# Mixers of a decoder step: masked B·C products kept in PSUM, rows loaded ahead of values, and the skip term added on VectorE

### What is the reference?

```python
cum = jnp.cumsum(dtc * a, axis=2)
decay = jnp.exp(jnp.where(causal, seg, -jnp.inf))      # seg = cum_i - cum_j
cb = jnp.einsum('bcign,bcjgn->bcijg', cc, bc)
y_diag = jnp.einsum('bcijgr,bcjgrp->bcigrp', cb[..., None] * decay * dtc[:, :, None], xc)
...
y = y_diag + y_off
y = y + xs * d_skip[:, None]                           # the skip term
y = y * silu(z)                                        # then RMS-normed per group
```

### Which lines change?

- `cb` is no longer an SBUF tensor but a view of `misc_ps`; `mask_cb` masks it in place, and `mix` reads it from PSUM. `chunk_start(n)` waits for all four mixes of chunk n-1 in place of `mask_cb(n-1)`.
- `norm_sums(n)` writes to `off_ps` (chunk 7: `misc_ps`); `states(n, 0)` waits for `keep_norm(n-2)`.
- `skip_x` and `skipped` go. `add_skip` becomes four `scalar_tensor_tensor` of 128 x 128 per half, each x tile times its skip factor plus y from PSUM.
- SyncE: `load_rows(n + 2)` stands behind `load_chunk(n + 2)` and ahead of `load_v(n + 1)`. `load_chunk(n)` waits for `add_skip(n-2, 1)` in place of `skip_x(n-2)`.

```diff
-        grown_0, cb, xw = sb("ssd_grown0", ...), sb("ssd_cb", [P, 2, P]), ...
+        grown_0, _, xw = sb("ssd_grown0", ...), sb("ssd_gap", [P, 2, P]), ...
-        skipped, own = sb("ssd_skip", [P, KD, P]), sb("sa_own", [P, D])
-        sq = sb("ssd_sq", [P, KD, P])
+        sq, own = sb("ssd_sq", [P, KD, P]), sb("sa_own", [P, D])
+        cb = misc_ps[:, 2 * P:4 * P].rearrange("p (g t) -> p g t", g=2)
...
+        def norm_ps(n):
+            return off_ps if n + 1 < NC else misc_ps
...
-                    sp.wait_ge(skip_made, n - 1)
+                    sp.wait_ge(y_skipped, 2 * (n - 1))
...
-                if n >= 1 and n + 1 < NC:
-                    load_rows(n + 1)
...
                 if n + 2 < NC:
                     load_chunk(n + 2)
+                    load_rows(n + 2)
                 if n + 1 < NC:
                     load_v(n + 1)
...
             def norm_sums(n):
                 pe.wait_ge(sq_summed, 2 * (n + 1))
-                pe.wait_ge(btok_kept, min(n + 3, NC))
-                pe.wait_ge(cb_masked, min(n + 3, NC))
+                if n + 1 < NC:
+                    pe.wait_ge(state_summed, 2 * (n + 2))
+                else:
+                    pe.wait_ge(mix_made, 4 * NC)
...
             def states(n, g):
+                    if n >= 2:
+                        pe.wait_ge(norm_kept, n - 1)
...
             def chunk_start(n):
-                    pe.wait_ge(cb_masked, n)
-                if n >= 3:
-                    pe.wait_ge(norm_kept, n - 2)
+                    pe.wait_ge(mix_made, 4 * n)
...
-            def skip_x(n):
-                ...
-                    skip_x(n + 1)
...
             def mask_cb(n):
                 dve.wait_ge(btok_kept, n + 1)
-                if n:
-                    dve.wait_ge(mix_made, 4 * n)
-                dve.tensor_tensor(cb[:], misc_ps[:, 2 * P:4 * P]...,
+                dve.tensor_tensor(cb, cb, kit.c(C_UPPER, P)...
...
             def add_skip(n, g):
                 dve.wait_ge(in_made, 2 * n + g + 1)
-                dve.wait_ge(skip_made, n + 1)
-                dve.tensor_tensor(y_chunk(n, g), y_ps[g][:]..., skipped[:, 4 * g:4 * g + 4, :], ALU.add)
+                for f in range(4 * g, 4 * g + 4):
+                    op = dve.scalar_tensor_tensor(out=y_all[:, f, n * P:(n + 1) * P], in0=xbc[n % 2][:, f, :],
+                                                  scalar=skip[:, f:f + 1], in1=y_ps[g][:, f % 4 * P:(f % 4 + 1) * P],
+                                                  op0=ALU.mult, op1=ALU.add)
```

More of the change, by code:

```diff
@@ L1518, in mixers @@
         kT, q_diag = sb("sa_k", [P, KB, KP, NKEYS]), sb("sa_qdiag", [P, NPAIR, R])
-        grown_0, cb, xw = sb("ssd_grown0", [P, NH // 2, P]), sb("ssd_cb", [P, 2, P]), sb("ssd_xw", [P, D])
+        grown_0, _, xw = sb("ssd_grown0", [P, NH // 2, P]), sb("ssd_gap", [P, 2, P]), sb("ssd_xw", [P, D])
         mixm_even, xbc_even, mixm_odd = sb("ssd_m0", [P, NH, P]), sb("ssd_xbc0", [P, XBC_TILES, P]), sb("ssd_m1", [P, NH, P])
@@ L1537, in mixers @@
         (zeroed, x_turned, bcb_made, x_kept, xdt_made, xw_made, btok_kept, cb_masked,
-         seg_low, seg_exp, mix_made, in_made, grown_exp, grown_made, skip_made, y_skipped,
+         seg_low, seg_exp, mix_made, in_made, grown_exp, grown_made, y_skipped,
          state_made, state_decayed, state_summed, gated, squared, sq_summed, normed, norm_kept, stored) = (
@@ L1542, in mixers @@
                  "cbmasked", "seglow", "segexp", "mixdone", "indone", "grownexp", "growndone",
-                 "skipdone", "yskipped", "stdone", "stdecayed", "stsummed", "gated", "squared",
+                 "yskipped", "stdone", "stdecayed", "stsummed", "gated", "squared",
                  "sqsummed", "normsum", "normkept", "stored"))
@@ L1557, in mixers @@
         mixed.normed, mixed.norm_kept, mixed.v_used, mixed.owned, mixed.o_kept = normed, norm_kept, v_used, owned, o_kept
-        mixed.stored, mixed.skip_made, mixed.v_split, mixed.gathered = stored, skip_made, v_split, gathered
+        mixed.stored, mixed.v_split, mixed.gathered = stored, v_split, gathered
         mixed.t_ps = t_ps
@@ L1734, in norm_sums @@
                 pe.wait_ge(sq_summed, 2 * (n + 1))
-                pe.wait_ge(btok_kept, min(n + 3, NC))
-                pe.wait_ge(cb_masked, min(n + 3, NC))
+                if n + 1 < NC:
+                    pe.wait_ge(state_summed, 2 * (n + 2))
+                else:
+                    pe.wait_ge(mix_made, 4 * NC)
                 for g in range(2):
-                    mm = pe.matmul(misc_ps[:, g * P:(g + 1) * P], kit.c(C_ONES, P), sq[:, 4 * g, :],
+                    mm = pe.matmul(norm_ps(n)[:, g * P:(g + 1) * P], kit.c(C_ONES, P), sq[:, 4 * g, :],
                                    start=True, stop=True)
@@ L1865, in weigh_x @@
                 pool.tensor_tensor(heads(xw[:]), heads(xdt[:]), per_head(decays[:, 1, n, :]), ALU.mult).then_inc(xw_made, 1)
-            def skip_x(n):
-                pool.wait_ge(loaded[n % 2], 16 * (n // 2 + 1))
-                if n:
-                    pool.wait_ge(y_skipped, 2 * n)
-                pool.tensor_tensor(skipped[:], xbc[n % 2][:, 0:KD, :],
-                                   skip[:].unsqueeze(2).broadcast_to([P, KD, P]), ALU.mult).then_inc(skip_made, 1)
             def sum_squares(n):
@@ L1914, in _ @@
             pool.wait_ge(zeroed, 5)
-            skip_x(0)
             for n in range(NC):
@@ L2045, in mask_cb @@
                 dve.wait_ge(btok_kept, n + 1)
-                if n:
-                    dve.wait_ge(mix_made, 4 * n)
-                dve.tensor_tensor(cb[:], misc_ps[:, 2 * P:4 * P].rearrange("p (g t) -> p g t", g=2),
-                                  kit.c(C_UPPER, P).unsqueeze(1).broadcast_to([P, 2, P]),
+                dve.tensor_tensor(cb, cb, kit.c(C_UPPER, P).unsqueeze(1).broadcast_to([P, 2, P]),
                                   ALU.mult).then_inc(cb_masked, 1)
-            def y_chunk(n, g):
-                return y_all[:, 4 * g:4 * g + 4, n * P:(n + 1) * P]
             def add_skip(n, g):
                 dve.wait_ge(in_made, 2 * n + g + 1)
-                dve.wait_ge(skip_made, n + 1)
-                dve.tensor_tensor(y_chunk(n, g), y_ps[g][:].rearrange("p (f t) -> p f t", f=4),
-                                  skipped[:, 4 * g:4 * g + 4, :], ALU.add).then_inc(y_skipped, 1)
+                for f in range(4 * g, 4 * g + 4):
+                    op = dve.scalar_tensor_tensor(out=y_all[:, f, n * P:(n + 1) * P], in0=xbc[n % 2][:, f, :],
+                                                  scalar=skip[:, f:f + 1], in1=y_ps[g][:, f % 4 * P:(f % 4 + 1) * P],
+                                                  op0=ALU.mult, op1=ALU.add)
+                op.then_inc(y_skipped, 1)
             def gate(n):
@@ L2089, in keep_norm @@
                 part = y_sums[:, :, n * P:(n + 1) * P]
-                dve.tensor_scalar(part, misc_ps[:, 0:2 * P].rearrange("p (g t) -> p g t", g=2), 2.0 / D, EPS,
+                dve.tensor_scalar(part, norm_ps(n)[:, 0:2 * P].rearrange("p (g t) -> p g t", g=2), 2.0 / D, EPS,
                                   ALU.mult, ALU.add).then_inc(norm_kept, 1)
```

### What did one profiled run look like?

One profiled execution on the slowest core, in us unless ns is written; L12 is line 12 of the kernel. 1 busy time (PEld: TensorE's weight loads), 2 busy tenths in 40 slices (PEclk: granted clock), 3 DMA queues, 4 the chain that ended last, 5 costly groups with the idle time before them and its releaser, 6 DMA issues.

```text
span 1900.7 us, 33872 instructions
## 1 busy us (share of the span) xinstructions
PE 1808.8 (95%) x12872; PEld 1673.7 (88%) x12872; DVE 1429.6 (75%) x1885; ACT 914.6 (48%) x1694; POOL 1113.1 (59%) x884
## 2 busy tenths in 40 slices
PE   8999999899999999887889999999999999999999
PEld 7999999888888899644457799999999999999999
DVE  5788830798888777598987564898777779787876
ACT  5443422687777777566752011343333344444442
POOL 4588740777866676256753222255555558787774
PEclk9999999999999999899989999999999999999999
DMA  5344433654545442899975525215433466434432
GB/s 186 143 175 179 171 138 90 138 126 121 116 114 142 120 129 79 280 312 303 310 227 208 189 90 200 91 46 195 156 126 150 156 234 256 159 134 150 147 136 93
DMA packets 139100, 309.34 MB, mean 163 GB/s; under 512 B 31659, under 2 KB 65323, under 8 KB 135228
## 3 DMA queue, kind: packets, MB, share of 16 engines
q1 hardware_dynamic: 115356, 271.15, 43.1%
q10 hardware_dynamic: 23584, 36.04, 5.7%
HBM read 222.42 MB, written 93.28 MB: 166 GB/s over the span
## 4 chain that ended last, share of the span: by engine, by line
PE 71%; DVE 11%; issue 6%; ACT 5%; DMA 4%; POOL 2%; SPq 0%; ACTq 0%; DVEq 0%; POOLq 0%
PE ff_ps L2736 32%; PE proj_ps L469 9%; PE dense_ps L1055 7%; PE wo_psa L2574 5%; PE proj_ps L552 3%; PE att_t_ps L1087 2%; DMA ssd_m<-tmp_cum_rows 2%; PE wo_psb L2703 2%; DVE silu_half L1216 1%; PE att_s_ps L1073 1%; PE wo_psa L2703 1%; DVE sa_vlo L2118 1%; PE att_s_ps L1074 1%; PE att_pv_ps L1104 1%; PE att_pv_ps L1102 1%
## 5 line engine op out<-in xcount | busy, mean ns | idle before, releaser
L2736 PE MATMUL ff_ps<-ff_set,ff_wring 128*128 128x264 f32 x5376 | 662.2, 286 | 8.9 <-DVE ff_set L3346 3.2
L2736 PEld LDWEIGHTS ff_ps<-ff_set,ff_wring 128*128 128x128 f32 x5376 | 659.6, 189 | 11.2 <-DVE ff_set L3346 3.6
L2408 POOL TENSOR_TENSOR ff_wring<-const,ff_wring 128x256 fp32r<-128x256 f32 (+1 forms) x192 | 213.6, 1116 | 146.7 <-ACT ff_wring L2901 146.5
L985 POOL TENSOR_SCALAR att_p<-att_p,att_rden 128x128 f32<-128x128 f32 (+6 forms) x112 | 196.8, 1766 | 116.3 <-DVE att_rden L1147 116.1
L2901 ACT ACTIVATE ff_wring<-const 128x256 fp32r<-128x256 f32 (+1 forms) x192 | 93.6, 489 | 221.9 <-PE ff_ps L2736 116.7
L3368 DVE TENSOR_TENSOR h<-h,ff_ps 128x528 f32<-128x528 f32 x192 | 133.1, 700 | 50.4 <-PE ff_ps L2736 47.8
L1282 ACT ACTIVATE att_pThi<-att_t_ps 128x512 fp32r<-128x512 f32 x192 | 93.3, 487 | 92.9 <-PE att_t_ps L1087 79.4
L1055 PE MATMUL dense_ps<-u_hi,w_hi 128*128 128x352 f32 x480 | 121.9, 335 | 4.7 <-POOL w_lo L254 2.1
L1169 DVE CUSTOM_DVE_ANT_0 att_p<-att_s_ps,att_bias 128x128 f32<-128x128 f32 (+7 forms) x128 | 94.8, 753 | 38.1 <-PE att_s_ps L1074 35.0
L2408 POOL TENSOR_TENSOR ff_wring<-wo_raw,ff_wring 128x256 fp32r<-128x256 f32 (+1 forms) x72 | 83.5, 1160 | 62.3 <-ACT ff_wring L2901 62.3
L1055 PE MATMUL dense_ps<-u_hi,w_lo 128*128 128x352 f32 x480 | 119.4, 330 | 0.0
(11 more groups left out here) (382 smaller groups left out, 4395.7 us busy)
## 6 DMA issues: line engine op xcount, KB each, us to landing
tmp_r_sets<-h SPq DMA_DIRECT2D x16, 1848.0 KB, 6.4
ff_setraw<-tmp_r_sets SPq DMA_DIRECT2D x56, 528.0 KB, 5.4
sa_k<-in_cache_k SPq DMA_DIRECT2D x32, 640.0 KB, 6.6
sa_v<-in_cache_v SPq DMA_DIRECT2D x40, 512.0 KB, 4.9
w_raw<-in_w_feat SPq DMA_DIRECT2D x36, 512.0 KB, 6.3
out_qk<-proj_out SPq DMA_DIRECT2D x16, 528.0 KB, 7.9
tmp_bias_rows<-tmp_table ACTq DMA_DIRECT2D x8, 1024.0 KB
att_bias<-tmp_bias_rows SPq DMA_DIRECT2D x16, 512.0 KB, 3.6
```

The source lines that it names most:

```text
L985: pool.tensor_scalar(slot(h, qt), slot(h, qt), rden[:, qt, :], None, ALU.mult).then_inc(normed, 1)
L2408: pool.tensor_tensor(w_set(n)[:, 1], operand(q, m), w_set(n)[:, 0].bitcast(F32), ALU.subtract).then_inc(fw_split, 1)
L2736: mm = pe.matmul(ff_ps[:, (b + g) * 512:(b + g) * 512 + HG], ws[:, wi, k, :], xs[:, xi, k, g * HG:(g + 1) * HG], start=(opens and k == 0 a ...
```

### How long did it take before?

| | |
|---|---|
| median of 3 runs | 1900.62 us |
| the profiled execution | 1902.48 us |
| its span in the trace | 1900.7 us |
| PE busy | 1808.8 us, 95% |
| VectorE, ScalarE, GpSimd busy | 1429.6, 914.6, 1113.1 us |
| mean granted TensorE clock | 0.987 of full speed |

### What was expected?

Late rows and stretched mixes were taken to bound the kernel, and transfers after the change. Chunk 0 gives 0, chunks 1 to 5 8.0, chunk 6 2.5, chunk 7 2.0: 12.5 us less, median 1888, range 1877 to 1897.

### Faster or slower?

New time over old: 0.9877, so faster.

The changed kernel takes 1878.37 us (median of 4 runs, 1877.65 to 1878.76) against 1901.69 for the kernel before in the same runs: a ratio of 0.9877, 95% interval 0.986 to 0.9894. That is 23 us less. The forecast was 1888 (12.5 less), the range 1877 to 1897. The time lies in the range, 1.4 us above its lower end, at the place of the rival "transfers don't bind" (1877).

The account below looks back on a forecast made before the run.

Parts of the forecast that it names:

- transfers don't bind: Rival: transfers need only 21.1 us per pass, so the compute side's 21.4 sets it; 23 us less, 1877; chance 0.17.
- the likeliest case: The forecast itself: transfers set a steady pass of 23.3 us, 12.5 us less in all, 1888; chance 0.45.
- What bounds the loop: Steady passes of 24.9 us: not bandwidth but ScalarE's wait for late rows and VectorE's stretched mixes set the pace.
- Mixes from PSUM: VectorE's 32 mixes fall from 1.459 to 0.679 us each, 3.1 us of its time per pass.
- Skip on VectorE: Eight operations of 0.283 us replace two of 0.676, +0.9 per pass; `split_v` 4 without GpSimd's `skip_x` gains 1.1.
- Sum of the compute side: Per pass, 3.0 at the exponent plus 1.1 from `split_v` 4, about 3.5 after friction: 21.4 us.
- What is late next: the transfers: Steady passes: 7.6 MB at 332 GB/s take 22.9 us, plus 0.4 for a remaining hole: 23.3 us.
- Chunks 1 to 5: Five steady passes falling from 24.9 to 23.3 us each: 8.0 us less.
- Chunk 0: First pass: mixes shrink by 2 us, but transfers are full at a share of 1.04: 0 gained.
- Chunks 6 and 7: Last passes: chunk 6 bound by the compute side, 2.5 less; chunk 7 gains from mixes and skip only, 2.0.
- Values late: Rival: ScalarE's wait for rows returns as a wait for value tiles; gain only 5 us, 1896; chance 0.18.
- The slower rival: The loop from value tile through casts, softmax and values to the next tile sets the pass; 1908; chance 0.05.

Follow-up runs that it names:

- 0.5 MB more: The changed kernel plus one 0.5 MB transfer per pass into a tensor nothing reads, between rows and values: 1880.7 us, ratio 0.988 to the kernel before.
- half of the keys: The changed kernel loading only the first half of each key tile from the second sequence on, 1.3 MB less per pass: 1874.6 us, ratio 0.9857.

### Why was the prediction right, and where it was not?

The direction was right and the time lies in the range; the size is nearly twice the likeliest case, and 1.5 us less would have been outside. By a sign that the prediction itself names (rates above 345 GB/s with a pass under 22) it was wrong, and the step is the one on transfers. Step by step:

- **What bounds the loop**: right. Late rows and stretched mixes are the two paths, and each pays little without the other: in a steady pass 0.6 us and nothing alone, 2.7 together. One reading was wrong: pass 6 of the kernel before does load rows (issued at 943.41, those of chunk 7); only the chunk's load is missing there. At 275 GB/s, with 344 reached in the first pass, bandwidth still did not set its length, so the conclusion stands.
- **Mixes from PSUM**: right, 0.675 where 0.679 was taken. That it is GpSimd that stretches a mix, and not the write, was left open there; the traces settle it (above).
- **Skip on VectorE**: one operation takes 0.338, not 0.283, inside the bound of 0.36. Four of them follow each other in 1.11 us against 0.68, though, so the cost per pass is the 0.9 that was taken. The lost GpSimd operation gave back `split_v` 4 (1.21). Taking the skip back cost 0.9 per pass, 1.1 less 0.5 having been worked out.
- **Sum of the compute side**: 4.1 less friction, a pass of 21.4; measured 21.5. That the sum fits is luck, since its split was off. 3.0 was expected ahead of the exponent and 1.1 behind; it was 4.0 and nothing. Ahead, scores start 1.7 us behind the last value tile's issue where they started 3.8 behind it, not 1.4 but 2.2 earlier. Behind, the shorter split is swallowed: TensorE waits for `weigh` (1.38), which stands behind `split_v` 3, still at 2.30. It had taken 2.08 before.
- **"What is late next: the transfers"** is the step that failed. I read 332 GB/s, the rate of 16 full microseconds, as a ceiling, and so made a pass of 23.3 us where the compute side gave 21.4. The steady passes then ran at 355 and, with 0.5 MB more, at 363. The 16 us hold z and the chunk's load, 1.3 of 5.3 MB in 512-byte rows; a mean of such a stretch is not the ceiling of the whole mix. That the small rows are what slows it was not tested and stays open. The run with half of the keys shows that even a share of 1.01 held nothing up.
- **Chunks 1 to 5**: 8.0 expected, 15.8 measured. **Chunk 0**: 0 expected since the transfers were at 1.04; 2.9 measured, at 363 GB/s in place of 344. The skip was not thought of there: alone it shortens pass 0 by 3.0 us, which no other part does alone. **Chunks 6 and 7**: 4.5 expected, 3.6 measured.
- **Outside the loop** nothing was expected. In the two traces the output projection gives 4.6 and the start takes 2.7; I count neither as the change's.
- **Rivals.** "Transfers don't bind" (0.17) is what happened, at its own pass (21.4) and time (1877). Its condition, value tiles near 400 GB/s alone, was in the rows and deserved more. "Values late" was there in small: 13.0 us of waits in place of 2.0, half of them once, at the start of pass 1, and 1.5 us in each steady pass. Half of the keys shortened pass 1 by 3 us. The slower rival needed the second value tile over 15 us after the first one's issue; values landed after 6.7 us at the median and 10.1 at the worst.

The limit of about 358 GB/s for HBM per core in the Trainium skill (DMA: Bandwidth & Descriptors, Bandwidth) gave 1880, nearer than my sum. The same section gives this figure for the case that both cores of a pair stream, and about 425 GB/s for a core alone with transfers of 16 MB, so for this program, which runs on one core, it need not be a ceiling. The traces fit that: 355 GB/s as a mean over 86 us, 363 over the four passes with 0.5 MB more, and 404 from 862 to 868 us after the change. That the estimate came close is luck as well, since the transfers did not set the pass.

```profile
862.00:868.00 6.00, 6.00 (x58) 4.34 (x58) 6.00 (x11) 4.77 (x10) 4.46 (x3) 1.00 1.02 404
```

### What carries over to other kernels?

Where two paths of about the same length meet in one instruction, measure both before judging either: here each fix alone was worth 0 to 7 us and all of them 23, and one fix alone lengthened TensorE's wait and came with a lower clock. A DMA share near 1 and the mean rate of a busy stretch are no ceiling; cutting bytes without touching the waits (here half of the keys) shows in one run whether transfers bind. Where an operation has very uneven lengths, compare its end with the ends on the other engines: a constant distance shows what it waited for. In a queue with one written order, look at what each load waits behind, not only at what it waits for.

### What did the runs show of the hardware?

- The share of the DMA engines did not measure the room left: at 1.01 the same bytes moved at 355 GB/s that at 0.93 moved at 305, and at 1.04 it was 363.
- A wait of 3.4 us on TensorE was followed by about 3 us at half clock within the same pass. In the kernel before, waits of at most 1.6 us left the steady passes at 1.00.
- VectorE operations with both inputs in SBUF waited for GpSimd's operation to end: the mixes ended 0.55 us behind it, and `split_v` about 1.1 us behind it (887.30 to 889.38 with GpSimd done at 888.30 before, 880.29 to 882.59 with 881.51 after). Mixes with one input in PSUM ran beside the same operation in 0.67 us.
- It goes the other way too: GpSimd's first sum of squares took 1.41 us before and 2.00 in the changed kernel's pass at 876.32, where it starts 0.9 us ahead of the end of a `split_v` (877.20) in place of 0.3 (884.00). Both times it ended 1.1 us behind the split.
